# The state-space stage of a two-block layer: an output product split over two waits, one short convolution moved forward, two depthwise parts and the convolution norm moved back

## The diff under test

TensorE's `pair_out` waited for both products (one semaphore) and for the states, and then ran the own and the earlier part chunk by chunk. It now waits for `Mm` alone, runs the eight matmuls of the own part, then waits for the states and for `Ab` on a semaphore of its own, and runs the six matmuls of the earlier part. `products` signals after each multiplication, which adds one drain. In the lead-in the fourth 4-tap convolution of group 0 is done in slot 3 instead of slot 4, and so ahead of that slot's depthwise part; the depthwise parts of slots (-1, 4) and (-1, 5) move to (4, 4) and (5, 1). The two norm matmuls come after strips 3 and 6 instead of 2 and 5 of `ssmout1`, and ACT's and DVE's work around them moves likewise by one strip.

```diff
             def pair_out(g, q):
                 w = work_bank(("y", g, q), q)
-                pe.wait_ge(sem("g_st"), 2 * g + q + 1)
                 pe.wait_ge(sem("g_cp"), 2 * g + q + 1)
                 for c in range(TT):
                     for hh in range(2):
-                        last = mm(w[..., c * P:(c + 1) * P], xdt[...], Mm[...], start=True, stop=(c == 0))
-                    for hh in range(2 if c else 0):
+                        mm(w[..., c * P:(c + 1) * P], xdt[...], Mm[...], start=(c == 0), stop=False)
+                pe.wait_ge(sem("g_st"), 2 * g + q + 1)
+                pe.wait_ge(sem("g_ca"), 2 * g + q + 1)
+                for c in range(1, TT):
+                    for hh in range(2):
-                        last = mm(w[..., c * P:(c + 1) * P], Ss[...], Ab[...], start=False, stop=True)
+                        last = mm(w[..., c * P:(c + 1) * P], Ss[...], Ab[...], start=False, stop=(c == TT - 1))
...
             for n in range(KT):
                 strip(AT["ssmout1"] + n, XB, xn=tiles_from("y1") if n == 0 else None)
-                if n == 2:
+                if n == 3:
                     norm(NORM["conv"])
-                if n == 5:
+                if n == 6:
                     norm(NORM["conv"] + 1)
...
# ScalarE
-                if n == 2:
+                if n == 3:
                     ps = wait_full(act, ("norm", NORM["conv"]))
...
-                for t in {2: (0, 1, 2), 3: (3, 4), 4: (5, 6, 7)}.get(n, ()):
+                for t in {3: (0, 1, 2), 4: (3, 4), 5: (5, 6, 7)}.get(n, ()):
                     square(cv(t), t, SQN["conv"] + t)
-                if n == 5:
+                if n == 6:
                     root(NORM["conv"] + 1, eps=LN_EPS)
...
# VectorE
-            dw_slots = {(-1, k): 1 for k in range(6)}
+            dw_slots = {(-1, k): 1 for k in range(4)}
-            for at_slot, n in (((4, 5), 1), ((7, 0), 1), ((7, 1), 1)):
+            for at_slot, n in (((4, 4), 1), ((4, 5), 1), ((5, 1), 1), ((7, 0), 1), ((7, 1), 1)):
...
                 TTop(Mm[:, :, :], Mm[:, :, :], cbm..., ALU.mult)
+                dve.drain().then_inc(sem("g_cp"), 1)
                 dve.wait_ge(sem("g_exp"), 2 * n + 2)
                 TTop(Ab[:, :, :], Ab[:, :, :], c.broadcast_to([P, 2, S]), ALU.mult)
-                dve.drain().then_inc(sem("g_cp"), 1)
+                dve.drain().then_inc(sem("g_ca"), 1)
...
-                    if g + 1 < GROUPS and (k < 3 or k == 4):
+                    if g + 1 < GROUPS and (k < 3 or k == (3 if g < 0 else 4)):
                         convolve(g + 1, min(k, 3))
...
-            for n in range(3):
+            for n in range(4):
                 out1(n)
             wait_read(dve, ("norm", NORM["conv"]))
             for n in range(KT):
...
                 if n in (3, 6):
-                    out1(n // 3 + 2)
+                    out1(n // 3 + 3)
...
-            out1(5)
+            out1(6)
             wait_read(dve, ("norm", NORM["conv"] + 1))
             nc.vector.reciprocal(rs2, std[:, :])
             dve.drain()
-            out1(6)
```

More of the change, by code:

```diff
@@ L761, in pair_out @@
                     for hh in range(2):
-                        last = mm(w[hh * 64:(hh + 1) * 64, c * P:(c + 1) * P],
-                                  xdt[:, c, q * P + hh * 64:q * P + (hh + 1) * 64],
-                                  Mm[:, hh, c * P:(c + 1) * P], start=True, stop=(c == 0))
-                    for hh in range(2 if c else 0):
+                        mm(w[hh * 64:(hh + 1) * 64, c * P:(c + 1) * P],
+                           xdt[:, c, q * P + hh * 64:q * P + (hh + 1) * 64],
+                           Mm[:, hh, c * P:(c + 1) * P], start=(c == 0), stop=False)
+                pe.wait_ge(sem("g_st"), 2 * g + q + 1)
+                pe.wait_ge(sem("g_ca"), 2 * g + q + 1)
+                for c in range(1, TT):
+                    for hh in range(2):
                         last = mm(w[hh * 64:(hh + 1) * 64, c * P:(c + 1) * P],
                                   Ss[:, c - 1, hh * 64:(hh + 1) * 64],
-                                  Ab[:, hh, c * P:(c + 1) * P], start=False, stop=True)
+                                  Ab[:, hh, c * P:(c + 1) * P], start=False, stop=(c == TT - 1))
                 last.then_inc(wk_done[q], 1)
```

## The computation

```python
# state-space branch: 8 groups of 4 heads, head width 64, state width 128
xbc = silu(causal_depthwise_conv(xbc, conv_w, conv_b))           # 4 taps
cb = einsum("bclgn,bcsgn->bgcls", c_mat, b_mat)
y_diag = einsum("bgcls,bgrcls,bcsgrp->bclgrp", cb, decay_in, xdt)       # own chunk
y_off = einsum("bclgn,bcgrpn,bgrcl->bclgrp", c_mat, prev, exp(a_cs))    # earlier chunks
y = y_diag + y_off + x * d_skip
y = y * silu(z);  yg = y * rsqrt(mean(y * y) + eps);  ssm = (yg * norm_g) @ out_w
# convolution branch
v = causal_depthwise_conv(val * sigmoid(gt), dw_w, dw_b)         # 31 taps, 1024 channels
v = silu(layer_norm(v, ln_g, ln_b)) @ pw_w + pw_b
mixed = (g_conv * v + g_ssm * ssm) @ w_out
```

## The kernel as it stood

| what | before |
|---|---|
| median time | 1946.58 us |
| time of the profiled execution | 1946.08 us |
| its span | 1944.3 us |
| PE busy over the span | 98% |
| PE busy, 946 to 1000 us | 49.41 of 54.00 us |
| PE busy, 1018 to 1061 us (one group) | 41.79 of 43.00 us |
| DVE and ACT busy in that group | 33.99 and 39.84 us |
| DVE idle before pair 0's output, group 4 and group 5 (from 1206.00 and 1255.87 us) | 6.91 and 3.54 us |
| ACT: first sigmoid of the `gconv` gates | 1443.24 us |

### One profiled run, no edit

The page is one execution under the profiler, slowest core; times in us unless marked ns, Lnnn a source line. Parts: engine busy times, 40 slices in busy tenths (PEclk is TensorE's granted clock), DMA queues, the critical chain, the costliest instruction groups (busy, mean ns, idle before and its releaser), DMA issues.

```text
span 1944.3 us, 26271 instructions
## 1 busy us (share of the span) xinstructions
PE 1898.3 (98%) x9382; PEld 1561.9 (80%) x9382; DVE 1014.5 (52%) x1637; ACT 1084.4 (56%) x1512; POOL 255.4 (13%) x299
## 2 busy tenths in 40 slices
PE   7999989999999999999989999999999989999998
PEld 6877778877888888878878888888788878888886
DVE  5466664435513232458888877688632273133134
ACT  7555566534433333454578997688574554344343
POOL 0100001110111111111111111111111101111110
PEclk9999999999999999999999999999999989999999
DMA  7854458853888889869877768877979839998884
GB/s 226 191 120 111 129 143 204 184 119 91 201 192 195 192 194 193 193 134 211 178 170 185 175 161 212 199 180 169 221 171 197 188 88 215 194 191 194 193 180 112
DMA packets 94346, 339.99 MB, mean 175 GB/s; under 512 B 10488, under 2 KB 10488, under 8 KB 93984
## 3 DMA queue, kind: packets, MB, share of 16 engines
q0 software_dynamic: 42480, 153.64, 43.7%
q1 hardware_dynamic: 47232, 169.14, 30.3%
q10 hardware_dynamic: 4528, 15.81, 2.3%
HBM read 334.27 MB, written 4.28 MB: 174 GB/s over the span
## 4 chain that ended last, share of the span: by engine, by line
PE 81%; DVE 10%; ACT 2%; DMA 2%; DVEq 2%; issue 2%; ACTq 1%; SPq 0%
PE bank L384 21%; PE bank L386 20%; PE bank L385 20%; DVE ssum L2042 5%; PE bank L495 2%; PE bank L497 2%; PE bank L496 2%; DMA wl<-in_weights 1%; PE work L512 1%; PE work L464 1%; PE bank L399 1%; PE bank L401 1%; PE bank L400 1%; DVE xt L2076 1%; PE work L762 1%
## 5 line engine op out<-in xcount | busy, mean ns | idle before, releaser
L958 ACT ACTIVATE wh<-raw 128x1024 fp32r<-128x1024 f32 x295 | 312.2, 1058 | 600.7 <-PE bank L386 535.0
L384 PE MATMUL bank<-XAh,wh 128*128 128x512 f32 x1392 | 549.2, 395 | 11.8 <-DVE XAl L1571 9.2
L386 PE MATMUL bank<-XAh,wl 128*128 128x512 f32 x1392 | 543.1, 390 | 0.0
L385 PE MATMUL bank<-XAl,wh 128*128 128x512 f32 x1392 | 542.7, 390 | 0.0
L938 POOL DMA_DIRECT2D wl<-in_weights x295 | 255.2, 865 | 1659.0 <-ACT wl L959 1622.6
L384 PEld LDWEIGHTS bank<-XAh,wh 128*128 128x128 f32 x1392 | 262.0, 188 | 69.7 <-issue 13.2
L959 ACT ACTIVATE wl<-raw 128x1024 fp32r<-128x1024 f32 x295 | 307.7, 1043 | 0.0
L386 PEld LDWEIGHTS bank<-XAh,wl 128*128 128x128 f32 x1392 | 261.9, 188 | 55.4
L385 PEld LDWEIGHTS bank<-XAl,wh 128*128 128x128 f32 x1392 | 262.1, 188 | 53.8 <-issue 0.7
L384 PE MATMUL bank<-XBh,wh 128*128 128x512 f32 x720 | 282.2, 392 | 0.4 <-DVE wl L1518 0.4
L385 PE MATMUL bank<-XBl,wh 128*128 128x512 f32 x720 | 280.6, 390 | 0.0
(11 more groups left out here) (354 smaller groups left out, 2130.4 us busy)
## 6 DMA issues: line engine op xcount, KB each, us to landing
raw<-in_weights SPq DMA_DIRECT2D x294, 512.0 KB, 6.4
wl<-in_weights POOLq DMA_DIRECT2D x287, 512.0 KB, 7.9
arena<-scratch ACTq DMA_DIRECT2D x20, 512.0 KB, 5.3
wraw<-in_weights SPq DMA_DIRECT2D x12, 512.0 KB, 7.3
raw<-in_weights SPq DMA_DIRECT2D x8, 384.0 KB, 3.6
wl<-in_weights POOLq DMA_DIRECT2D x8, 384.0 KB, 6.1
h<-in_xT SPq DMA_DIRECT2D x4, 512.0 KB, 7.4
spill<-cst ACTq DMA_DIRECT2D x8, 256.0 KB, 5.6
```

The source lines that it names most:

```text
L384: mm(bank[s][:, 0:w], hi, tile(X[0], k, w), start=(n == 0), stop=False)
L385: mm(bank[s][:, 0:w], hi, tile(X[1], k, w), start=False, stop=False)
L386: last = mm(bank[s][:, 0:w], lo, tile(X[0], k, w), start=False, stop=(n == len(kts) - 1))
L958: act_(wh[j % 4][:, :], raw[a % 2][:, :], ACT.Copy)
```

## On the chip

The edit hardly moved the run time (-0.24%).

The changed kernel takes 1940.68 us (median of 16 runs, 1938.15 to 1947.02) against 1946.43 us of the kernel before (16 runs, 1944.39 to 1951.79). The ratio is 0.9976 with a 95% interval of 0.9967 to 0.9984, so 3.1 to 6.4 us were gained, 0.16 to 0.33%.

A forecast was written before the change was run, and what follows sets the result against it. The prediction took TensorE, 98% busy, to bound the kernel, its waits adding straight to the end: 1946.6 - 4.6 (lead-in) - 4.6 (output pairs) + 0.5 (second waits) = 1937.9 us. It predicted 1938.0 us, range 1934.5 to 1942.0.

The forecast's parts named there:

- the lead-in: Group 0, before the states: TensorE's two waits of 2.3 us, for the fourth convolved tile and DVE's product, vanish; -4.6 us.
- the output pairs: TensorE's waits for the second product shrink: -0.8 us in each of five pairs, -0.6 us in group 0; -4.6 us.
- a second wait in each pair: The added second wait inside each of 16 output pairs may cost a little: +0.5 us.
- the norm: Convolution norm matmuls and work around them move one strip together; the 2.0 us wait before the second stays: 0 us.
- The moved depthwise parts: In groups 4 and 5, where DVE idled 6.9 and 3.5 us, parts of about 3.3 us should fit.
- The way to slower: Moved parts land on TensorE (+6.6 us), gconv strips wait a strip (+5.7 us), ending near 1950 us; slower: chance 0.03.

## Looking back

### Why the prediction was right in direction and range, and where two terms were too large

The prediction was 1938.0 us (1934.5 to 1942.0), as 1946.6 less 4.6 for the lead-in, less 4.6 for the output pairs, plus 0.5 for a second wait in each pair, and 0 for the norm. Measured were 1940.68 us, inside the range, and 3.1 to 6.4 us of gain where 8.7 were forecast. The range held although the stage gave less than half of what the sum had for it. TensorE bounds this stage, and the gain is waiting time of TensorE that was taken out: at the end of the state-space stage it stood 4.14 us nearer than before to the first small matmul of the changed stage, from which all positions here are counted (423.28 against 427.42 us). The prediction had 8.7 us there, since it took it that TensorE's few waits add straight to the end. That is the step that failed: most of the other 4.6 us went into waits that stood behind the ones removed.

- **The lead-in, forecast at -4.6 us: the largest part of the gain, but too large by a third.** Both waits of 2.3 us vanished, and the two small products behind them came nearer by 2.5 and 4.95 us. But the next one, the first output pair of group 0, then waited 1.8 us, and behind it 3.05 us were left (51.13 against 54.18 us). The failed step is to count both waits in full at the end, as if nothing stood behind them. ScalarE reached the exponentials for this pair only 2.3 us sooner (40.34 us, 988.70 less 948.36, against 42.61 us, 988.59 less 945.98), VectorE idled 2.9 us for them and then made two products ahead of the reading of the states, whose PSUM bank TensorE needs. With the lead-in part alone on the kernel before, the wait was 1.7 us, so it is not due to the split; 2.26 us were left behind the pair there, since ScalarE came to the exponentials 0.9 us later than in the changed kernel, by delays (0.6 us in VectorE's convolution, 0.3 us for streamed weights) that stand ahead of all that the split changes. With the states of that pair read before the products it was gone, and the pair ended 1.84 us sooner.
- **The output pairs, forecast at -4.6 + 0.5 us: about -1.1 us.** The mechanism worked: the 5.7 us for the second product, six waits, became 0.7 us in three. From one small product to the pair behind it the six waits had cost about 6.1 us (in groups 1, 2, 3, 5 and 6 the distance was 13.18, 13.19, 12.35, 13.38 and 12.80 us, against 11.90 without a wait; in group 0 0.68 us). In the changed kernel 0.45 us of that were left ahead of the pairs and 1.4 us in their middle (three times 1.34 us and once 1.10 us from own to earlier part, against 0.93 without a wait), so 4.2 us were gained there. The 4.6 us of the forecast took 0.8 us from each of five pairs, though the rows gave 5.1 us for the five, of which 0.3 us each was to stay, so 3.6 us; 3.5 us were measured, and 0.7 us in group 0. The failed step is that the pairs were summed without what stands next. In three groups TensorE came to the second turn of the following group before VectorE, busy with 6.6 us of depthwise work, had read the pair's output from the bank that the turn writes. From the first turn to the product of C and B it then took 1.96 us instead of 1.20, 2.3 us in all. Before the sums of the last group 0.2 us more were lost (6.18 us behind its last pair instead of 5.98). The second wait cost 0.03 us in a pair that waits for nothing (7.29 against 7.26 us from the pair to the next small product), some 0.4 us in all, as forecast. That makes 4.2 - 2.3 - 0.2 - 0.4 = 1.3 us against 1.09 measured from the first pair to the stage's end. With the split alone on the kernel before, that distance fell by 0.9 us, and the kernel's ratio was 0.9993 (0.9981 to 1.0005), which does not tell it from the kernel before: the split's share rests on the traces.
- **The norm, forecast at 0: right, as far as the trace shows; no run moved it alone.** The wait before its second matmul was 2.04 us before and 2.03 us after. Both matmuls and the work between them moved by the same strip, and the next small matmuls behind the norm and its strips (1516.00 us before, 1514.22 us after) stand 142.6 us behind the stage's last ones in both traces.
- **The moved depthwise parts, forecast to fit: right.** VectorE still idled 3.58 us before the output of group 4's first pair (6.91 before) and 1.61 us before that of group 5 (3.54 before).
- **The way to slower,** depthwise parts that land on TensorE and gates that hold up the `gconv` strips, did not occur: ScalarE's first sigmoid of the gates came at 493.10 us (1441.46 less 948.36) against 497.26 us before. (A strip took 5.44 us there, not the 5.7 us that the forecast gave this way.)

The main cause of the measured outcome is thus the lead-in: 3.05 of the 4.14 us were gained by the end of the first output pair, and up to there the split had no wait to shorten, as that pair waits for the reading of the states with and without it. Alone, on the kernel before, it took 1942.02 us, ratio 0.9974 (0.9963 to 0.9985), which is as good as the whole change by the times; in its trace it was 2.26 us ahead behind the first pair and 2.7 us at the end of the stage. Behind the first pair the whole change gained 1.09 us, the split alone 0.9 us and the lead-in alone 0.5 us. The split adds little because more than half of what it saves goes into waits for a PSUM bank that VectorE has not read yet. That the bank ate the largest part of the rest is shown by the changed kernel with its outputs in banks of their own and nothing else altered: it took 1936.28 us, ratio 0.9942 (0.9926 to 0.9959) to the kernel before, and was 3.25 us further ahead at the end of the stage. (A further 1.6 us of its trace came behind the stage, where its granted clock was 1.00 over 35 us and that of the changed kernel 0.95.)

From the first small matmul of the stage to the end of the kernel the traces differ by 4.5 us (993.8 against 998.3 us), so 4.14 us of it lie in the stage, and it agrees with the 3.1 to 6.4 us of the times. The profiled execution took 1943.98 us, above the median of 1940.68, with a lower granted clock in places that the change does not touch.

### What to carry to other kernels

A wait that is taken away is worth its length only down to the next condition behind it. So for each wait removed, list what the bounding engine does next and when the operands, and also the buffer that it writes, would be ready if it came that much sooner. An accumulator that is shared with the neighbour before and the neighbour behind turns an earlier start into a wait for the reader; "own part first" begins only when its bank is free. Where two waits in a row are removed, ask also what a third engine was doing meanwhile. Where banks are free, giving the accumulator its own can be worth more than splitting the product: here it added 3.25 us in the trace, against about 1.1 us for the split.

### What was not expected of the hardware

The granted clock was not the same in executions of nearly the same program: in the changed kernel's trace it was 0.97 from 240 to 290 us where it was 1.00 before, and in the trace with the split alone 0.89 from 985 to 1001 us, where twelve state matmuls took 2.80 us instead of 1.58. Two profiled spans can thus differ by microseconds in code that is identical; distances inside one stage compare better than spans, and only where the clock agrees.

So did waits for streamed weights: right ahead of the exponentials of the first pair ScalarE idled 0.80 us for them in the changed kernel, 1.14 us with the lead-in alone, and not at all in the changed kernel with the states read first.
